# Eight adaLN modulation matrices moved from in front of the layers into gMLP and the RWKV scans, and packed in TensorE's column groups

**Profiler page.** How to read it: one execution, slowest core, us unless ns; L and a number is a source line. 1 busy time by engine, 2 the same in 40 slices (tenths; PEclk the granted TensorE clock), 3 DMA queues, 4 the chain that set the end, 5 groups by cost and what they waited for, 6 DMA issues and landing times.

```text
span 3411.9 us, 64317 instructions
## 1 busy us (share of the span) xinstructions
PE 3228.1 (95%) x23962; PEld 2689.3 (79%) x23962; DVE 2182.6 (64%) x4215; ACT 1091.7 (32%) x1625; POOL 444.3 (13%) x194
## 2 busy tenths in 40 slices
PE   8898898899999999999999768899999999999998
PEld 2684875799998888888877424899998888887876
DVE  0455364596766777767853893696767777667843
ACT  0332231333233333333233432433323333332333
POOL 0430000455000000000000460554000000000000
PEclk9897999999999999999999888999999999999999
DMA  8342011334333333333333223333333333333331
GB/s 299 130 142 99 4 52 29 105 118 124 108 101 123 117 117 122 115 120 111 105 117 98 62 86 99 100 124 121 108 105 120 115 121 117 117 123 105 110 118 68
DMA packets 103839, 373.19 MB, mean 109 GB/s; under 512 B 12320, under 2 KB 14368, under 8 KB 103456
## 3 DMA queue, kind: packets, MB, share of 16 engines
q1 hardware_dynamic: 103712, 371.40, 34.5%
HBM read 369.52 MB, written 1.84 MB: 109 GB/s over the span
## 4 chain that ended last, share of the span: by engine, by line
PE 88%; DVE 6%; issue 3%; ACT 1%; DMA 1%; POOL 0%; DVEq 0%; ACTq 0%; SPq 0%
PE bank L1200 35%; PE bank L1282 32%; PE bank L961 4%; PE bank L1148 3%; PE bank L990 3%; PE bank L1259 2%; PE bank L943 2%; PE bank L1274 1%; DVE arena L1804 1%; PE bank L934 1%; DMA ring<-in_w_tiles 1%; PE bank L1210 1%; DVE arena L1812 0%; PE bank L971 0%; DVE gated L1389 0%
## 5 line engine op out<-in xcount | busy, mean ns | idle before, releaser
L1200 PE MATMUL bank<-h_parts,split 128*128 128x384 f32 x6912 | 1268.8, 339 | 21.9 <-POOL h_parts L586 19.9
L1200 PEld LDWEIGHTS bank<-h_parts,split 128*128 128x128 f32 x6912 | 1197.2, 189 | 29.3 <-issue 17.3
L1282 PE MATMUL bank<-split,coef_parts 128*128 128x512 f32 x4608 | 1105.2, 395 | 10.3 <-DVE coef_parts L1731 10.2
L646 ACT ACTIVATE split<-ring 128x1024 fp32r<-128x1024 f32 x544 | 575.7, 1059 | 1367.4 <-PE bank L1282 695.8
L1282 PEld LDWEIGHTS bank<-split,coef_parts 128*128 128x128 f32 x4608 | 855.1, 189 | 184.3 <-DVE coef_parts L1731 10.7
L1724 DVE TENSOR_TENSOR split<-ring,split 128x1024 fp32r<-128x1024 f32 x440 | 536.3, 1219 | 142.8 <-ACT split L646 142.5
L579 POOL TENSOR_TENSOR split<-ring,split 128x1024 fp32r<-128x1024 f32 x104 | 263.5, 2537 | 656.2 <-ACT split L646 656.2
L1731 DVE TENSOR_TENSOR coef_parts<-gated,coef_parts 128x384 fp32r<-128x384 f32 x256 | 141.9, 555 | 279.5 <-ACT coef_parts L824 279.3
L1701 DVE TENSOR_TENSOR hot_i<-iota_h,routes_t 128x1536 f16<-128x1536 f16 x256 | 243.4, 951 | 10.7 <-ACT gated L799 10.7
L961 PE MATMUL bank<-ring,silc 128*2 128x512 f32 x384 | 175.7, 616 | 17.3 <-DMA ring<-in_w_tiles 10.4
L1772 DVE SCALAR_TENSOR_TENSOR gated<-bank,gated 128x384 f32 (+1 forms) x128 | 71.3, 557 | 142.1 <-PE bank L1259 142.1
(11 more groups left out here) (244 smaller groups left out, 2623.0 us busy)
## 6 DMA issues: line engine op xcount, KB each, us to landing
ring<-in_e_u SPq DMA_DIRECT2D x256, 512.0 KB, 3.6
ring<-in_e_v SPq DMA_DIRECT2D x256, 512.0 KB, 3.5
ring<-in_w_tiles SPq DMA_DIRECT2D x183, 512.0 KB, 4.2
x_sb<-in_x_t SPq DMA_DIRECT2D x2, 768.0 KB, 7.3
y_t<-gated SPq DMA_DIRECT2D x4, 384.0 KB, 2.5
smallm<-in_mixer SPq DMA_DIRECT2D x1, 1375.5 KB, 8.9
smallm<-in_mixer SPq DMA_DIRECT2D x1, 1375.0 KB, 8.6
small<-in_small SPq DMA_DIRECT2D x1, 736.0 KB, 4.4
```

The costliest lines, as they stand in the source:

```text
L646: act.activation(split[:, 2 * p_ * D:(2 * p_ + 1) * D], ring[:, r * D:(r + 1) * D], ACT.Copy)\
L1200: mm = pe.matmul(out, part(e, x, c * P, (c + 1) * P), hp4[:, y, c, :], start=(c == 0 and x == 0 and y == 0), stop=(c == DC - 1 and x == 1))
L1282: mm = pe.matmul(bank[2 * b + hf][:, :], cp4[:, sl, x, b * P:(b + 1) * P], part(e, y, hf * 512, (hf + 1) * 512), start=False, stop=True, s ...
```

**Starting point.**

| measure | value |
|---|---|
| time, median of 3 (lowest, highest) | 3414.64 us (3414.43, 3417.5) |
| the profiled execution's own time | 3413.74 us |
| its span | 3411.9 us |
| PE, DVE, ACT busy | 3228.1, 2182.6, 1091.7 us |
| mean granted TensorE clock | 0.971 |
| modulation products (L961), busy | 175.7 us, 384 passes of 616 ns |

**Computes.**

```python
def _modulation(cvec, w, b):
    return (jax.nn.silu(cvec) @ w + b)[:, None, :]

def _chunk_gmlp(u, vb, i, p):
    ...
    sp = jnp.einsum('gpq,ncqgd->ncpgd', p['w_s'][i], vb) + p['b_s'][i].T[None, None, :, :, None]
    return u * sp.reshape(n, T, B_W)

def _mixer_ab(h, i, p, s0):
    z = h @ p['w_in_ab'][i]
    ...
    ya, s_fin = _rwkv7_bidir(za, s0, i, p)
    yb = _chunk_gmlp(u, vb, i, p)
    y = jnp.concatenate([ya.astype(h.dtype), yb.astype(h.dtype)], axis=-1) @ p['w_out_ab'][i]
    return y, s_fin

def _layer(x, mod, l, p, s0, seg_len):
    sh1, sc1, gt1, sh2, sc2, gt2 = jnp.split(mod.astype(x.dtype), 6, axis=-1)
    h = _rmsnorm(x, p['norm1'][l]) * (1 + sc1) + sh1
    ...
    x = x + gt1 * y
    h = _rmsnorm(x, p['norm2'][l]) * (1 + sc2) + sh2
    x = x + gt2 * _peer(h, l, p)
    return x, s_fin
```

**Modification.** Matrices 2 to 9 are read after the input projection: 2 and 3 in gMLP, 4 and 5 in front of direction 0, 6 and 7 in its scan, 8 in front of direction 1, 9 in its scan. A step takes two tiles; their four halves are written to four groups of partitions of one bank, each on a group of columns of the array, after the bank is zeroed. The turn adds the two groups of each half by a constant matrix `sel`. The first norm's squares and mean come before matrices 0 and 1, and x is loaded first. RWKV's jobs take seven banks. gMLP's bias becomes one product of 384 columns per head instead of three of 128.

```diff
@@ -95,9 +95,8 @@
 
 
 
-STREAM = [("mod%d" % _k, DC) for _k in range(6)] + [("in", IN_CH), ("mod6", DC), ("mod7", DC), ("mod8", DC),
-                                                ("mod9", DC), ("out", 8), ("peer0", SEQ_TILES), ("pw1", 16),
-                                                ("mod10", DC), ("mod11", DC), ("pw2", 8), ("peer1", SEQ_TILES)]
+STREAM = [("mod0", DC), ("mod1", DC), ("in", IN_CH)] + [("mod%d" % _k, DC) for _k in range(2, 10)] + [
+    ("out", 8), ("peer0", SEQ_TILES), ("pw1", 16), ("mod10", DC), ("mod11", DC), ("pw2", 8), ("peer1", SEQ_TILES)]
 POS, _at = {}, 0
 for _part, _n in STREAM:
     POS[_part] = _at
...
@@ -205,6 +204,14 @@
 for _d in range(2):
     RW_JOBS += [(_d,) + j for j in pair_jobs(_d)] + [(_d,) + j for j in scan_jobs(_d)]
 RW_AT = {j[:3]: i for i, j in enumerate(RW_JOBS)}
+RW_BANKS = 7
+MOD_STEP, MOD_EVAC, MOD_TURN, MOD_ADD = {}, {}, {}, {}
+for _k, _d, _s in ((6, 0, 0), (7, 0, 2), (9, 1, 0)):
+    for _q in range(4):
+        MOD_STEP[RW_AT[(_d, "US"[_q % 2], _s + _q // 2)]] = (_k, _q)
+for _k, _d, _s in ((6, 0, 2), (9, 1, 2)):
+    for _t in (MOD_EVAC, MOD_TURN, MOD_ADD):
+        _t[RW_AT[(_d, "X", _s)]] = _k
 RW_EV = []
 _c = {"A": 0, "V": 0}
 for _j in RW_JOBS:
...
+        sil3 = silc.rearrange("p (c g) -> p c g", g=2)
         nil = sm("zeros").bitcast(BF16)
+
+        def mod_bank(k):
+            return bank[2 + k if k < 2 else 7 if k < 10 else 6]
+
+        def half_bank(p):
+            return bank[4 + p if p < 3 else 0]
 
         def norm_bufs(which):
...
@@ -533,16 +546,15 @@
 
             sp.dma_start(small[:, :], small_d).then_inc(s_small, 16)
             xd = x_t.rearrange("(c p) t -> p c t", p=P)
+            for c in (0, 4):
+                sp.dma_start(x3[:, c:c + 4], xd[:, c:c + 4]).then_inc(s_x, 16)
             half = NMIXER // 2
             for n in range(N_DENSE0):
                 load(n, w_tiles[n])
 
-                if n in (16, 24):
-                    c = 0 if n == 16 else 4
-                    sp.dma_start(x3[:, c:c + 4], xd[:, c:c + 4]).then_inc(s_x, 16)
-                if n == 32:
+                if n == POS["in"] + 4:
                     sp.dma_start(smallm[:, 0:half], mixer_d[:, 0:half]).then_inc(s_mixer, 16)
-                if n == 40:
+                if n == POS["in"] + 6:
                     sp.dma_start(smallm[:, half:], mixer_d[:, half:]).then_inc(s_mixer, 16)
 
             sp.wait_ge(rw_evV, RW_EV[RW_AT[(1, "S", 1)]][1])
...
@@ -631,10 +643,8 @@
                 act.wait_ge(dense_used, dense(POS["mod%d" % k] + 7))
                 if k >= 2:
                     act.wait_ge(row_mm, k - 1)
-                for hf in range(2):
-                    ins = act.activation(mrow[:, (k % 2) * D + hf * 512:(k % 2) * D + (hf + 1) * 512],
-                                         bank[2 * (k % 2) + hf][0:2, :], ACT.Copy)
-                ins.then_inc(row_ready, 1)
+                act.activation(mrow[:, (k % 2) * 512:(k % 2 + 1) * 512], mod_bank(k)[:, :], ACT.Copy)\
+                   .then_inc(row_ready, 1)
 
             def round_tile(l, e, it=None):
...
@@ -665,6 +675,9 @@
                     act.activation(sq3[:, c, :], x3[:, c, :], ACT.Square).then_inc(sq_ready, 1)
                 act.wait_ge(ss_ready, u + 1)
                 act.activation(root, bank[0][:, 0:T], ACT.Sqrt, bias=epsb[:, 0:1]).then_inc(rt_ready, 1)
+                if (l, which) == (0, 0):
+                    mod_evac(0)
+                    mod_evac(1)
                 if which < 2:
                     act.wait_ge(mod_ready, 2 * l + which + 1)
                     if (l, which) == (0, 0):
...
@@ -743,21 +754,25 @@
                     act.activation(tmp1[:, p, :], bank[p][:, 0:TS], ACT.Sigmoid,
                                    bias=sm("w0", 4 * d + p, 4 * d + p + 1)).then_inc(lw_ev, 1)
                     act.wait_ge(lw_mm, 8 * d + 2 * p + 2)
-                    act.activation(tmp2[:, p, :], bank[4 + p][:, 0:TS], ACT.Sigmoid,
+                    act.activation(tmp2[:, p, :], half_bank(p)[:, 0:TS], ACT.Sigmoid,
                                    bias=sm("a0", 4 * d + p, 4 * d + p + 1)).then_inc(lw_ev, 1)
 
+                if d == 0:
+                    mod_evac(4)
                 act.wait_ge(lw_sum, 2 * d + 2)
                 act.activation(rt_, tmp3, ACT.Exp, scale=-DECAY).then_inc(ex_ready, 1)
...
 
                 for j, (dd, name, g, e) in enumerate(RW_JOBS):
+                    if j in MOD_EVAC and dd == d:
+                        mod_evac(MOD_EVAC[j])
                     if dd != d or e != "A":
                         continue
                     act.wait_ge(rw_mm, j + 1)
...
@@ -777,6 +792,8 @@
                         act.activation(dst[:, 0:w], ps[:, 0:w], ACT.Copy).then_inc(rw_evA, 1)
                     else:
                         act.activation(dst, ps[:, :], ACT.Copy).then_inc(rw_evA, 1)
+                if d == 0:
+                    mod_evac(7)
...
@@ -947,20 +964,30 @@
             pe.sem_inc(tok_mm, 2)
             pe.sem_inc(tile_used, SPLIT)
             pe.wait_ge(silc_ready, 1)
-            sil = silc[:, :].rearrange("p (c g) -> p c g", g=2)
-
-            def mod_rows(k):
-
-                if k >= 2:
-                    pe.wait_ge(row_ready, k - 1)
-                for c in range(DC):
+            def mod_step(k, q):
+
+                if q == 0:
+                    if 2 <= k < 10:
+                        pe.wait_ge(mod_added, k)
+                    elif k >= 10:
+                        pe.wait_ge(row_ready, k)
+                    pe.matmul(mod_bank(k)[:, :], nil[:, 0:P], nil.unsqueeze(1).to_broadcast([P, 2, 2 * P]),
+                              start=True, stop=True)
+                for c in (2 * q, 2 * q + 1):
+                    landed(POS["mod%d" % k] + c)
+                for c in (2 * q, 2 * q + 1):
                     n = POS["mod%d" % k] + c
-                    landed(n)
                     for hf in range(2):
                         o = (n % RING) * D + hf * 512
-                        mm = pe.matmul(bank[2 * (k % 2) + hf][0:2, :], sil[:, c, :], ring[:, o:o + 512],
-                                       start=(c == 0), stop=(c == DC - 1))
+                        g = 32 * (hf + 2 * (c % 2))
+                        mm = pe.matmul(mod_bank(k)[g:g + 2, :], sil3[:, c, :], ring[:, o:o + 512],
+                                       start=False, stop=True, skip_group_check=True)
                     mm.then_inc(dense_used, 1)
+
+            def mod_rows(k):
+
+                for q in range(4):
+                    mod_step(k, q)
 
             def mod_turn(k):
                 pe.wait_ge(row_ready, k + 1)
...
@@ -968,16 +995,16 @@
                     pe.wait_ge(mod_added, k)
                 for c in range(8):
                     o = MOD_COL + 2 * c
-                    mm = pe.matmul(bank[7][:, o:o + 2], mrow[:, (k % 2) * D + c * P:(k % 2) * D + (c + 1) * P],
-                                   sm("ident", 0, 2)[0:2], start=True, stop=True)
+                    r, hf = (k % 2) * 512 + c % 4 * P, c // 4
+                    mm = pe.matmul(bank[7][:, o:o + 2], mrow[:, r:r + P], sm("sel", 2 * hf, 2 * hf + 2),
+                                   start=True, stop=True)
                 mm.then_inc(row_mm, 1)
 
-            for k in range(6):
-                mod_rows(k)
-                if k >= 1:
-                    mod_turn(k - 1)
-            mod_turn(5)
             norm_pe()
+            mod_rows(0)
+            mod_rows(1)
+            mod_turn(0)
+            mod_turn(1)
             for m in range(IN_CH):
                 if m >= 4:
                     pe.wait_ge(z_evac, m - 3)
...
@@ -997,35 +1024,39 @@
                 pe.matmul(bank[g][:, 0:T], sm("mean_p"), gv[:, g, :], start=True, stop=True).then_inc(st_mm, 1)
             for g in range(4):
                 pe.wait_ge(act_ready, g + 1)
-                pe.matmul(bank[4 + g][:, 0:T], sm("mean_p"), gs[:, g, :], start=True, stop=True).then_inc(st_mm, 1)
+                pe.matmul(half_bank(g)[:, 0:T], sm("mean_p"), gs[:, g, :], start=True, stop=True).then_inc(st_mm, 1)
             pe.wait_ge(st_in, 4)
-            mod_rows(6)
-            pe.wait_ge(row_ready, 7)
+            mod_step(2, 0)
             for g in range(4):
                 pe.wait_ge(gm_norm, g + 1)
+                if g == 0:
+                    pe.wait_ge(st_rt, 4)
                 for b in range(3):
                     mm = pe.transpose(bank[g][:, b * P:(b + 1) * P], gc[:, g, b * P:(b + 1) * P], sm("ident"))
                 mm.then_inc(gm_t, 1)
+                if g < 3:
+                    mod_step(2, g + 1)
             for g in range(4):
                 pe.wait_ge(gm_te, g + 1)
+                pe.matmul(half_bank(g)[:, 0:T].rearrange("p (b t) -> p b t", t=P), sm("ones")[0:1],
+                          sm("b_s", g * P, (g + 1) * P)[0:1].unsqueeze(1).to_broadcast([1, 3, P]), start=True,
+                          stop=False, skip_group_check=True)
```

(100 more changed lines are left out.)

**After the run.** Run time went down by 1.3%.

The changed kernel took 3369.73 us (median of 4, 3367.77 to 3372.88) against 3414.53 us before; the ratio is 0.9869, with a 95% interval of 0.9852 to 0.9886. It is 44.8 us faster. The forecast was 3344 us: the range up to 3370 held the time by 0.3 us, but only 45 of the 71 us came.

What follows compares the result with a forecast made beforehand. Up to direction 0's pair products, a chain with modulation lying bare was taken to bound the kernel. Gains of 68 (start) and 21 (gMLP) less 18 given back made 71 us, so 3344 us, 8 times in 10 between 3322 and 3370.

Steps and rivals of the forecast that it cites:

- 68 (start): Before the input projection: 16 tiles ahead of it, x first; it starts near 68 us instead of 135.98, minus 68 us.
- 21 (gMLP): In gMLP: two matrices hide behind DVE's layer norm and the tile loads; minus 21 us with the single bias product.
- 18 (given back): Costs: twelve scan steps about 8 us, three turns with an eviction about 8, seven banks and DVE's addition waits 2.
- Column groups do overlap: In the matrices' steps: if four column groups overlap, a matrix costs 4 to 7 us instead of 14.
- sign of overlap: Placed in the scans: 64x64 products every 29 ns, half of the 54 ns needed at modulation's rate, so array parts overlap.
- In front of direction 0 two matrices were to fit in for nothing: Before direction 0: two more matrices fit behind DVE's preparation; no separate gain or cost in the sum.
- Seven banks instead of eight: A cost given back: together with DVE's waits for an addition, 2 us.
- The strongest way to the other side: Column groups run serially, scan steps 3.4 us, gMLP gains nothing, first projection hardly moves; some 40 us cancel, ending at 3420.

**Why the prediction was right in its direction and too large.**

The changed kernel is 44.8 us faster, where 71 us were forecast as 68 (start) + 21 (gMLP) - 18 (given back). The time lies 0.3 us inside the stated range, less than the 5 us between this kernel's own runs: that the range held is luck.

**The main cause is the place of four matrices, and it came as forecast.** The time before the input projection fell by 66 us, from 135.98 to 70.02 us, because only 16 weight tiles instead of 48 stand ahead of it, and because the norm's squares and mean are done while they stream. The forecast said 68. The proof is the changed kernel with matrices 2 to 5 back in front of the input projection, still packed: it took 3426.37 us, 56.6 us slower than the changed kernel and 12.7 us slower than the kernel before. Some 14 of the 56.6 us are, by an estimate, its packed matrices waiting for each other (69.3 us for the four, against 13.84 us for an unpacked one); even without them the move is worth about the whole gain.

**Column groups do overlap, as forecast; what that is worth as a whole was not measured.** At the rate of the unpacked passes, 0.43 us each (13.84 us for 32), the eight passes of a step would need 3.44 us; the trace has 0.97 to 1.04 us, 3.3 to 3.5 times as fast. The Trainium skill, "TensorEngine Tiling (Array Packing)", section "Theoretical Speedup", gives up to 4 times for a dimension of at most 32. By that rule, the trace agrees and stays a little below it. The forecast took its sign of overlap, 64x64 products every 29 ns, for one of the scans; the row lies in direction 0's pair products, but it is rightly read. With the four products of a step in two column groups they ran two at a time, 1.82 us a step, and the kernel took 3374.65 us, only 4.9 us more. Two things hid the longer steps: they waited for tiles anyway, and a TensorE that works longer was granted the higher clock.

**The step that failed was gMLP: forecast minus 21 us, measured minus 7.5 (60.3 to 52.8 us).** The forecast let both of gMLP's matrices hide behind VectorE's layer norm and the tile loads. The first does, but it gains little by it: the norm takes almost as long as the unpacked matrix took, and from the start of the stage to the first product behind the norm it is 19.8 us instead of 21.9. The second doesn't hide. Its steps stand behind the products, and with the first one's turn they hold 14.1 us of the chain, 4.57 of them a wait for tiles, where the unpacked matrix held 17.1.

The products themselves, with one bias product a head instead of three, need 12.6 instead of 13.8 us, and there it is the clock. In the kernel before, the unpacked matrix of 13.84 us kept TensorE busy up to them. They began at 2.4 GHz (0.41 us for two passes), and from 258 us on the clock was 0.50 (0.72 us). After the change TensorE worked only 2.35 us between 170 and 176 us, behind VectorE; from 176 us on the granted clock was 0.50, which is 1.2 GHz, and it stayed there up to 203 us. With two products of a step at a time it worked 4.38 us between 170 and 176 us, and the clock stayed 1.00 up to 190. Filling the idle time with products of zeros brought a head's bias product from 1.57 to 0.84 us and the stage from 52.8 to 45.8 us; the steps with two products at a time, which are longer work of the useful kind, brought it to 45.2 us. The Trainium skill, "TensorE: Matmul & The Clock Gate", section "What's actually happening", says the clock is set by how busy TensorE has recently been. The trace agrees: over the stretch of these products it was 0.50 in the changed kernel, 0.67 in the kernel before, 0.85 with the products of zeros and 0.87 with two products at a time. The clock is thus about 7 us of the 13.5 that are missing. The rest is the second matrix, which stays in the chain: with both of gMLP's matrices back in front of the input projection the stage took 44.3 us, 8.5 less, with a bias product at 1.57 us as in the changed kernel.

**The term that was too small was what the scans and preparations give back: forecast 18 us, measured 31.2.** The 31.2 are 20.6 in the two scans, 2.9 in the pair products, and 3.3 and 4.4 in front of the two directions. In front of direction 0 two matrices were to fit in for nothing; its chain waits for their tiles for 7.01 and 4.76 us. I counted the steps and turns on TensorE, but no wait for weights, because the DMA engines stood nearly idle there (a share of 0.02). But the ring has four slots, a step takes two, and the next two tiles are asked for only when a step has released them: one wait in the first scan is 6.77 us, with the DMA share of its two windows at 0.50 and 0.59. With only half of each of these tiles loaded the kernel took 3359.52 us, 10.2 us less, and the first scan 37.4 instead of 45.2 us. That shows the supply as the cause; whether more slots would do as well as fewer bytes no run shows. The 6.0 us by which that scan is still longer than before (31.4) and the 5.6 of the second are steps and turns, near the forecast. In front of direction 1 the cause of the 4.4 us stays open. The clock there is 0.57 instead of 0.96, a turn stands ahead of the first product, and the chain has a wait for tiles of 6.67 us; with two products at a time the clock was 0.75 and that part took 30.1 us instead of 30.3, with half tiles 29.4.

**Seven banks instead of eight** cost at most a few tenths: direction 1's pair products take 66.5 us instead of 66.2. The 2.6 us of direction 0's come with a clock of 0.85 in their first 18 us, where the kernel before had 1.00; that link was read, not tested.

**The strongest way to the other side** was column groups that run one after another, with gains and losses of some 40 us that cancel, and tile pairs that starve the start. The groups overlap, and no kernel that was run had steps one after another. Tile pairs do wait at the start, 6.47, 4.77 and 4.54 us, but the projection moved all the same: its 16 tiles and their turns were done at 51 us, where the forecast had 52.

With half of each tile left out and the products of zeros put in, both at once, the kernel took 3351.21 us, 7 us from the forecast: the two omitted effects, supply and clock, make up 18.5 of the 25.7 us.

**What to carry to other kernels.**

Work that only a later stage needs should not stand in front of the first long stage, where its whole cost is paid. Where it is moved into another engine's stretch, only the part that is done before the next chained product is hidden, and a shorter form of it gains nothing while that engine takes as long. When such work is put into a latency-bound stretch, ask when its operands' slots come free: idle DMA engines don't help if the slots are released a pair at a time, just before the next pair is wanted. And a faster form of the work in a wait can lower the clock of what follows it, so price the chained products behind a thinned stretch at the lower clock.

**What the runs showed of the hardware.**

Four f32 products with 2 stationary columns and 128 rows each, on four groups of 32 columns, run together: eight passes of 512 columns took 0.97 us at full clock and 1.89 us at a granted clock of 0.50. On two groups they run two at a time, 1.82 us at full clock, even when both products of the first group stand ahead of the second group's in the kernel. Products of bf16 zeros count as activity for the clock: with them the stretch 161 to 180 us had 1.00, where the changed kernel had 0.81 from 163 to 184 us. And the denser packing lowers the granted clock: over the whole kernel it was 0.954 with four products at a time and 0.964 with two, and with half tiles 0.953 and 0.964.
